# Four wide products that nobody reads, ahead of each head's scores in an eight-core decoder step

## The chip, the cores and the metric

The kernel runs on the 8 cores of one Trainium2 chip. One program runs on every core with its own inputs; no core waits for another. The metric is the device time of the slowest core in microseconds. Before the change it is 1151.38 us, the median of 3 runs (1148.8 to 1151.6).

## What is computed

One inference step of a two-layer decoder for a prompt of 512 positions and 8 samples of one position each (samples read a paged cache of 1024 positions). Every layer is a half-step SwiGLU feed-forward block, a token mixer, and a second half-step feed-forward block, each followed by a residual and a layer norm. The first layer's mixer, the one that matters here, has 8 forgetting-attention heads and 8 retention heads of 64 dimensions:

```
s = einsum('bqhd,bkhd->bhqk', q, k) * (HEAD_DIM ** -0.5)
s = s + (cq[..., None] - ck[..., None, :])        # cumulated log forget gates
s = where(mask, s, -inf); p = softmax(s); of = einsum('bhqk,bkhd->bqhd', p, v)
qk = einsum('bihd,bjhd->bhij', qf, kf) * dmask     # retention, decayed
y  = concat([of, silu(gr) * head_norm(ret)]) @ w_out
```

## The kernel before

**Work per core.** Each core owns 64 prompt positions plus a halo of 2 and two sample slots, 68 rows in all (`ROWS`). Up to the even mixer's keys and values it computes all 512 columns for itself; from there on only its 68 rows. The weights stream from HBM in chunks of 1 MB (`raw<-w_all`, line 492). ScalarE rounds each chunk to a high part (`w_hi`, line 1117), VectorE makes the low part (`w_lo`, line 1368), and every product is three TensorE matmuls, high by high, low by high, high by low (`parts`, lines 706 to 711). The three-part products run in the fast 32-bit type (`fp32r`, one instruction each); a plain float32 product shows as two instructions.

**Attention.** Lines 929 to 982 on TensorE. Each core has 68 query rows against 512 keys. `fox_scores(h)` (lines 931 to 937) makes head h's scores in bank `h % 2` of the accumulation memory: three products of 64 rows (`kf_hi`, `kf_lo` by `qf_hi`, `qf_lo`), then two of 8 rows (`neg_head` by `c_hi`, `c_lo`, lines 936 and 937) that subtract the key's cumulated gate. It waits first until the mask has been added to the scores two heads back (`masked`), which frees the bank, and until the low keys are there. Heads 0 and 1 are scored ahead of the loop. The loop body for head h then issues, in this order: the retention scores (line 950, 64 rows), the turning of the softmax numerators (line 956, waits for the exponentials `exp_made`), `fox_scores(h + 2)` where h is under 6, the product with the values (line 974, 128 rows, waits for `probs_copied`), and the retention products (line 978 with 128 rows, waits for `decayed`; line 980 with 64 rows).

**The other engines in the loop.** VectorE (lines 1652 to 1688) multiplies the retention scores by the decay (1656), adds the mask and takes the maximum for the next head (`masked_scores`, 1646 and 1648), and in heads 0 to 3 multiplies and sums the samples' pages of keys (1666 and 1667, two pairs a head). ScalarE copies the turned numerators (1258) and takes the next head's exponential (1250). GpSimd fetches the samples' value pages once the key pages have been read (645). SyncE's queue waits for the last scores before it loads one more weight chunk (lines 616 and 617), for the last decay (618) and for the last retention product (620) before one more each.

**After the loop.** The prompt's retention state (line 991, 32 instructions of 128 rows), the samples' values (1000), the placing and turning of the results (1005, 1011), then the output product of the mixer and the remaining feed-forward and mixer blocks.

**Products for the clock that are there already.** In `turn_row` (lines 1044 and 1045), ahead of each later block's turning, the kernel issues 16 products of 128 rows by 512 columns (`WARM = 16`) whose result is overwritten.

Of the kernel before, what the change touches and what calls it, by code (L numbers as in the profile page):

```python
# [37 lines left out]
ROWS = PR + SLOTS  # L38
# [22 lines left out]
FIRST = 4  # L61
RAW_RING = 4
UP = PR + TAPS * SLOTS
WARM = 16


# [40 lines left out]
def cut_set(c):  # L107

    return c % 2 if c < FREE_FROM else ((1, 0, 2)[(c - FREE_FROM) % 3])
# [161 lines left out]
def build_step(nc, a, out):  # L271
# [7 lines left out]
    with ExitStack() as ctx:  # L279
# [9 lines left out]
        def put(name, shape, at, dt=F32):  # L289
            return nc.alloc_sbuf_tensor_at(name, shape, dt, offset=at)  # L290

        def row_of(at, sizes):

            tiles = {}
            for name, (shape, *dt) in sizes.items():
                tiles[name] = put(name, shape, at, *dt)
                at += (4 * int(np.prod(shape[1:])) + 31) // 32 * 32
            return tiles, at
# [56 lines left out]
        for u, part in enumerate((  # L355
# [25 lines left out]
        kf_hi = put("kf_hi", [128, 4, COLS], R_ADA, F32R)  # L381
# [16 lines left out]
        c_sb, up, z, z_tap, mixed = row_of(R_TMP, {  # L398
            "c_sb": ([ROWS, 512],), "up": ([128, KT, UP],), "z": ([128, 4, UP - HALO],), "z_tap": ([128, 4, UP - HALO],),
            "mixed": ([128, 4, ROWS],)})[0].values()  # L400

        ps = ctx.enter_context(nc.psum_tensor("ps", [128, 8, 512], F32))

        def cst(name, rows=128):
            return const[0:rows, CONST[name][0]:CONST[name][1]]
# [14 lines left out]
        def turned_bank(b):  # L420
            return ps[:, b, 0:4 * ROWS].rearrange("p (t c) -> p t c", t=4)
# [7 lines left out]
        def ev(name):  # L429
            if name not in named:  # L430
                named[name] = ctx.enter_context(nc.semaphore(name))
            return named[name]
# [272 lines left out]
        def _(pe):  # L705
            def parts(into, left, right, first, final):

                (l_hi, l_lo), (r_hi, r_lo) = left, right
                for step, (l, r) in enumerate(((l_hi, r_hi), (l_lo, r_hi), (l_hi, r_lo))):
                    mm = pe.matmul(into, l, r, start=first and step == 0, stop=final and step == 2)  # L710
                return mm
# [219 lines left out]
            def fox_scores(h):  # L931
                pe.wait_ge(*((ev("masked"), h - 1) if h >= 2 else (ev("q_wide_made"), h + 1)))
                pe.wait_ge(ev("kf_lo_made"), h // 2 + 1)
                r, m = half_of(h), h // 2
                parts(ps[0:ROWS, h % 2, :], (qf_hi[r, m, :], qf_lo[r, m, :]), (kf_hi[r, m, :], kf_lo[r, m, :]), True, False)
                pe.matmul(ps[0:ROWS, h % 2, :], neg_head[:, h, :], c_hi[:, :], start=False, stop=False)
                pe.matmul(ps[0:ROWS, h % 2, :], neg_head[:, h, :], c_lo[:, :], start=False, stop=True).then_inc(ev("scored"), 1)

            pe.wait_ge(ev("c_copied"), 2)
            pe.wait_ge(ev("own_cut"), 2)  # L940
            pe.wait_ge(ev("q_slot_made"), SLOTS)
            fox_scores(0)
            fox_scores(1)
            for h in range(NH):
                pe.wait_ge(*((ev("decayed"), h - 1) if h >= 2 else (ev("v_wide_made"), 1)))
# [12 lines left out]
                if h + 2 < NH:  # L958
                    fox_scores(h + 2)
# [19 lines left out]
                for s in range(SLOTS):  # L979
                    mm = pe.matmul(ps[0:ROWS, 7, columns], q_slot[half_of(h), s, h // 2, :], new_state[half_of(h), s, h // 2, :],  # L980
                                   start=False, stop=s == SLOTS - 1)
# [14 lines left out]
            for s in range(SLOTS):  # L996
                pe.wait_ge(ev(f"v_in{s}"), 16)
                for g in range(KEYS):
                    u = g % 4
                    mm = pe.matmul(ps[32 * u:32 * u + 32, 4 + s, :], p_pad[:, s, g, :], pages[:, s, g, :] if g < RUN else v_new[:, s, :],  # L1000
                                   start=g < 4, stop=g > KEYS - 5)
# [38 lines left out]
            def turn_row(n):  # L1040

                c = AT["in", n, 0, 0]
                pe.wait_ge(ev("lo_dve"), c + 1)
                for u in range(WARM):
                    pe.matmul(ps[0:ROWS, 6, :], h_hi[:, u % KT, :], w_hi[cut_set(c)][:, 512 * (u % 4):512 * (u % 4) + 512], start=True, stop=True)
# [297 lines left out]
        def _(dve):  # L1343
# [30 lines left out]
            def link(instruction):  # L1374
                chained[0] += 1
                instruction.then_inc(ev("chained"), 1)

            def rest():

                dve.wait_ge(ev("chained"), chained[0])  # L1380

            def chain(instruction):
                link(instruction)
                rest()
# [414 lines left out]
            for n in range(EVEN + 1, NSUB):  # L1799
# [27 lines left out]
                else:  # L1827
# [3 lines left out]
                    def convolve(half):  # L1831
# [4 lines left out]
                        link(dve.tensor_copy(up[:, tiles, 0:PR], turned_bank(bank)[:, :, 0:PR]))  # L1836
                        link(dve.tensor_copy(up[:, tiles, PR + 2:UP:TAPS], turned_bank(bank)[:, :, PR:ROWS]))
                        rest()
                        chain(dve.tensor_scalar(up[:, tiles, 0:HALO], up[:, tiles, 0:HALO], cst("halo_live"), None, ALU.mult))
                        n_out = UP - HALO  # L1840
                        wide = lambda j: conv_w[:, j, tiles].unsqueeze(2).to_broadcast([128, 4, n_out])
                        chain(dve.tensor_tensor(z[:, :, :], up[:, tiles, 2:UP], wide(2), ALU.mult))
                        for j in (1, 0):
# [96 lines left out]
```

## Time and profile before

| | us |
|---|---|
| median of 3 runs, slowest core | 1151.38 |
| the profiled execution: its time | 1154.16 |
| its span, first to last instruction, slowest core (core 1) | 1152.4 |
| spans of the other seven cores | 1136.4 to 1146.5 |

The profile is of one execution, on its slowest core. All views have times in microseconds from the start of the span. A matmul's duration in a row includes the time that its result takes to come out, so that rows on TensorE overlap: the step from one start to the next is what an instruction costs in a row of them. `PEclk` is the clock granted to TensorE as a share of 2.4 GHz; it has two levels, 1.00 (2.4 GHz) and 0.50 (1.2 GHz), and a number in between is a stretch with both.

### The profile page before, as it was taken

How to read it: one execution, taken by the hardware profiler on the slowest of the kernel's cores; microseconds unless marked ns; L12 is line 12 of the kernel's file. 1: busy time of each engine (PE TensorE's matmuls, PEld its weight loads, DVE VectorE, ACT ScalarE, POOL GpSimd, SP SyncE). 2: the span in 40 equal slices, each digit the busy share in tenths (PEclk: the TensorE clock that was granted, in tenths of full speed). 3: DMA queues.
4: the chain of work that ended last, by engine and by line, in shares of the span. 5: the costliest groups of instructions: out<-in, count | busy, mean ns of one | idle time of the engine just before them, and what ended most of it. 6: DMA issues, size and time to landing. Idle time of an engine off the chain costs nothing.

```text
span 1152.4 us, 11870 instructions; the slowest of 8 cores (1136.4 to 1152.4 us)
## 1 busy us (share of the span) xinstructions
PE 1052.3 (91%) x4788; PEld 682.3 (59%) x4788; DVE 715.1 (62%) x759; ACT 431.3 (37%) x410; POOL 53.7 (5%) x54
## 2 busy tenths in 40 slices
PE   5689899999999999984999889989998999979995
PEld 1256566866667766763788447845655665545663
DVE  0445555265554555447351668379989989879886
ACT  1122122112221122212323451137776775745773
POOL 0200000000000000006300020000000000000000
PEclk9889899999999999996999875599999999989998
DMA  6898887267784287371313652589999999997970
GB/s 195 299 343 246 285 290 280 80 221 288 285 291 194 76 294 293 116 259 48 106 74 110 212 218 82 175 289 297 342 343 334 345 341 338 334 357 228 339 285 10
DMA packets 41627, 274.90 MB, mean 239 GB/s; under 512 B 6184, under 2 KB 6824, under 8 KB 10340
## 3 DMA queue, kind: packets, MB, share of 16 engines
q1 hardware_dynamic: 39332, 261.50, 64.9%
q0 software_dynamic: 2240, 12.63, 3.4%
q8 instruction: 38, 0.62, 0.2%
q14 instruction: 17, 0.14, 0.1%
HBM read 272.67 MB, written 1.44 MB: 238 GB/s over the span
## 4 chain that ended last, share of the span: by engine, by line
PE 75%; DVE 12%; DMA 5%; ACT 4%; issue 2%; SPq 1%; POOL 1%; DVEq 0%; ACTq 0%
PE ps L710 59%; PE ps L731 6%; DVE w_lo L1368 3%; ACT w_hi L1117 2%; DMA ada_w<-w_ada 2%; DMA e_lnb<-ln_b 1%; PE ps L950 1%; DMA const<-t_const 1%; PE ps L1025 1%; PE ps L755 1%; PE ps L974 1%; POOL h_rows L662 1%; PE ps L740 1%; PE ps L978 1%; DVE x L1753 1%
## 5 line engine op out<-in xcount | busy, mean ns | idle before, releaser
L1368 DVE TENSOR_TENSOR w_lo<-raw,w_hi 128x2048 fp32r<-128x2048 f32 x162 | 370.4, 2291 | 277.3 <-ACT w_hi L1117 276.4
L1117 ACT ACTIVATE w_hi<-raw 128x2048 fp32r<-128x2048 f32 x166 | 317.3, 1912 | 315.9 <-PE ps L710 310.1
L710 PE MATMUL ps<-w_hi,h_hi 128*68 128x512 f32 (+1 forms) x416 | 167.1, 402 | 11.9 <-DVE w_lo L1368 8.6
L710 PE MATMUL ps<-w_hi,h_lo 128*68 128x512 f32 (+1 forms) x416 | 165.5, 398 | 0.0
L710 PE MATMUL ps<-w_lo,h_hi 128*68 128x512 f32 (+1 forms) x416 | 165.4, 398 | 0.0
L710 PE MATMUL ps<-h_hi,w_hi 128*128 128x512 f32 x384 | 159.2, 415 | 1.4 <-DVE h_lo L1407 1.4
L710 PE MATMUL ps<-h_lo,w_hi 128*128 128x512 f32 x384 | 151.4, 394 | 0.0
L710 PE MATMUL ps<-h_hi,w_lo 128*128 128x512 f32 x384 | 151.1, 394 | 0.0
L710 PEld LDWEIGHTS ps<-h_hi,w_hi 128*128 128x128 f32 x384 | 73.0, 190 | 69.4 <-issue 54.5
L710 PEld LDWEIGHTS ps<-w_hi,h_hi 128*68 128x68 f32 (+1 forms) x416 | 63.3, 152 | 45.8 <-DVE w_lo L1368 10.9
L731 PE MATMUL ps<-ada_w,cond_act 128*32 128x512 f32 x576 | 81.7, 646 | 4.3 <-DMA ada_w<-w_ada 4.2
L710 PEld LDWEIGHTS ps<-w_lo,h_hi 128*68 128x68 f32 (+1 forms) x416 | 63.2, 152 | 34.1 <-issue 1.0
L710 PEld LDWEIGHTS ps<-h_lo,w_hi 128*128 128x128 f32 x384 | 73.0, 190 | 16.6
L710 PEld LDWEIGHTS ps<-w_hi,h_lo 128*68 128x68 f32 (+1 forms) x416 | 63.4, 153 | 30.7 <-issue 1.2
L710 PEld LDWEIGHTS ps<-h_hi,w_lo 128*128 128x128 f32 x384 | 73.3, 191 | 13.4
L710 PE MATMUL ps<-w_hi,g_hi 128*128 128x512 f32 x176 | 68.6, 390 | 0.2
L710 PE MATMUL ps<-w_lo,g_hi 128*128 128x512 f32 x176 | 68.5, 389 | 0.0
L710 PE MATMUL ps<-w_hi,g_lo 128*128 128x512 f32 x176 | 68.5, 389 | 0.0
L710 PE MATMUL ps<-w_hi,hid_hi 128*68 128x512 f32 x148 | 60.2, 407 | 3.8 <-DVE hid_lo L1852 2.7
L710 PE MATMUL ps<-w_hi,hid_lo 128*68 128x512 f32 x148 | 59.9, 405 | 0.0
L710 PE MATMUL ps<-w_lo,hid_hi 128*68 128x512 f32 x148 | 59.7, 404 | 0.0
L1158 ACT ACTIVATE silu_big<-ps 128x512 f32<-128x512 f32 x22 | 13.1, 597 | 94.4 <-PE ps L710 94.4
(285 smaller groups left out, 1036.6 us busy)
## 6 DMA issues: line engine op xcount, KB each, us to landing
raw<-w_all SPq DMA_DIRECT2D x166, 1024.0 KB, 11.9
ada_w<-w_ada SPq DMA_DIRECT2D x72, 1024.0 KB, 7.7
x<-x_in SPq DMA_DIRECT2D x4, 512.0 KB, 8.9
m_lng<-ln_g POOLq DMA_DIRECT2D x5, 272.0 KB, 5.3
m_lnb<-ln_b POOLq DMA_DIRECT2D x5, 272.0 KB, 9.5
m_gate<-mods POOLq DMA_DIRECT2D x5, 264.0 KB, 4.6
decay<-t_decay SPq DMA_DIRECT2D x1, 1088.0 KB, 7.8
order<-t_order SPq DMA_DIRECT2D x1, 1024.0 KB, 5.8
```

Source lines behind the costliest of these rows:

```text
L662: pool.tensor_tensor(row, x[:, j, w], (e_scp if j else e_sc0)[:, w], ALU.mult).then_inc(ev("scaled"), 1)
L710: mm = pe.matmul(into, l, r, start=first and step == 0, stop=final and step == 2)
L731: mm = pe.matmul(into[32 * u:32 * u + 32, :], cond_act[:, i % 2 * 4 + u, :], ada_w[i % ADA_RING][:, u, :], start=i % 2 == 0 and (u > 0 or ...
L740: mm = pe.transpose(ps[:, bank + half, t * 128:(t + 1) * 128], h_rows[n][j % len(h_rows[n])][:, (4 * half + t) * 128:(4 * half + t + 1) * ...
L755: mm = pe.matmul(ps[:, 2 * (g % 2) + u, :], cst(sel), ada_sums[g % 2][:, :], start=True, stop=True)
L950: mm = pe.matmul(ps[:, 4 + h % 2, j * ROWS:(j + 1) * ROWS], kr_t[half_of(h), h // 2, j * 128:(j + 1) * 128], qr_t[half_of(h), h // 2, :], ...
L974: mm = pe.matmul(ps[0:ROWS, 6, columns], probs_t[h % 2][:, j, :], vf_tok[:, j, columns], start=j == 0, stop=j == TT - 1)
L978: pe.matmul(ps[0:ROWS, 7, columns], ret[h % 2][:, j, :], vr_tok[:, j, columns], start=j == 0, stop=False)
L1025: pe.matmul(into, h_hi[:, 4 * q + t, :], part, start=q == 0 and t == 0 and half == 0, stop=False)
L1117: act.activation(w_hi[cut][:, :], raw[slot][:, :], ACT.Identity).then_inc(ev("hi_done"), 1)
L1158: act.activation(silu_big[:, u, :], ps[:, first_bank + 2 * u, :], ACT.Silu).then_inc(ev("silu"), 1)
L1368: dve.tensor_tensor(w_lo[cut][:, :], raw[slot][:, :], w_hi[cut][:, :].bitcast(F32), ALU.subtract).then_inc(ev("lo_dve"), 1)
```

## The change

A constant `HOT = 4`, and a loop in `fox_scores`: behind its two waits and ahead of the scores, four products of all 128 rows of `qf_hi[:, 0, :]` (68 columns) with `kf_hi[:, 0, :]` (512 columns). They go to the bank that the scores are about to go to, each with `start=True` and `stop=True`, so that the first score product, which has `start=True` as well, overwrites them. Nothing waits for them by name, and no wait, transfer or buffer changes. There are 32 of them, four for each of the eight heads.

```diff
 UP = PR + TAPS * SLOTS
+HOT = 4
 WARM = 16
...
                 pe.wait_ge(ev("kf_lo_made"), h // 2 + 1)
                 r, m = half_of(h), h // 2
+                for u in range(HOT):
+                    pe.matmul(ps[0:ROWS, h % 2, :], qf_hi[:, 0, :], kf_hi[:, 0, :], start=True, stop=True)
                 parts(ps[0:ROWS, h % 2, :], (qf_hi[r, m, :], qf_lo[r, m, :]), (kf_hi[r, m, :], kf_lo[r, m, :]), True, False)
```

## Rows read from the trace of the kernel before

**Rows 1.** The page: span, and the granted clock in 40 slices of the span.

```profile
span 1152.4 us, 11870 instructions; the slowest of 8 cores (1136.4 to 1152.4 us)
...
PEclk9889899999999999996999875599999999989998
```

**Rows 2.** Span and mean granted clock of the cores, the two slowest.

```profile
core 1: 1152.4 us, clock 0.936
...
core 6: 1146.5 us, clock 0.933
```

**Rows 3.** Stretches: length; PE, PEld, DVE, ACT, POOL busy; clock; DMA share; GB/s.

```profile
682.60:684.60 2.00, 2.00 (x9) 0.85 (x8) 1.93 (x9) 0.50 (x2) 0.00 (x0) 1.00 0.26 81
684.80:689.40 4.60, 3.23 (x11) 2.07 (x10) 4.57 (x12) 3.25 (x5) 0.00 (x0) 0.50 0.19 73
689.50:741.10 51.60, 51.11 (x282) 37.80 (x282) 31.95 (x44) 8.98 (x23) 1.91 (x2) 0.50 0.32 115
741.50:746.00 4.50, 4.50 (x22) 4.50 (x23) 3.89 (x10) 0.63 (x1) 0.00 (x0) 0.50 0.84 264
746.20:756.00 9.80, 9.17 (x60) 3.52 (x59) 3.46 (x6) 2.65 (x5) 2.12 (x4) 1.00 0.65 174
```

**Rows 4.** TensorE in order of time, 682 to 748: start, us, what, idle before.

```profile
682.61 0.45 PE L710 MATMUL ps<-kf_hi,qf_hi 64*68 64x512 f32 x1
...
684.06 0.44 PE L710 MATMUL ps<-kf_hi,qf_hi 64*68 64x512 f32 x1
...
686.05 1.97 PE L950 MATMUL ps<-qr_t,kr_t 64*128 64x68 f32 x8
689.48 0.68 PE L956 MATMUL ps<-const,probs 68*128 68x68 f32 x4 [1.45 <-ACT probs L1250]
...
696.54 0.71 PE L956 MATMUL ps<-const,probs 68*128 68x68 f32 x4
697.18 0.69 PE L710 MATMUL ps<-kf_hi,qf_hi 64*68 64x512 f32 x1
697.67 0.62 PE L710 MATMUL ps<-kf_hi,qf_lo 64*68 64x512 f32 x1
698.10 0.62 PE L710 MATMUL ps<-kf_lo,qf_hi 64*68 64x512 f32 x1
...
699.70 1.17 PE L974 MATMUL ps<-vf_tok,probs_t 128*68 128x64 f32 x8
...
701.71 0.37 PE L980 MATMUL ps<-new_state,q_slot 64*68 64x64 f32 x1
...
703.62 0.71 PE L956 MATMUL ps<-const,probs 68*128 68x68 f32 x4
...
741.50 6.02 PE L991 MATMUL ps<-vr_tok,kr_tok 128*128 128x128 f32 x32
```

**Rows 5.** The chain of work that ended last, 681 to 689: start, us, what.

```profile
681.20 4.84 DMA out_k<-kf_own
...
688.52 0.82 ACT probs L1250 x2
```

**Rows 6.** VectorE in order of time, one head of the loop.

```profile
696.64 0.44 DVE L1656 TENSOR_TENSOR ret<-ps,decay 128x272 f32<-128x272 f32 x1 [1.53 <-PE ps L950]
...
701.95 1.22 DVE L1667 TENSOR_REDUCE s_past<-pages 128x16 f32<-128x1024 f32 x1
```

**Rows 7.** TensorE in order of time, two places behind attention.

```profile
768.27 3.87 PE L1045 MATMUL ps<-w_hi,h_hi 128*68 128x512 f32 x16
...
1026.78 0.69 PE L710 MATMUL ps<-w_hi,hid_hi 128*68 128x512 f32 x1 [2.67 <-DVE hid_lo L1852]
```

**Rows 8.** Stretches later on, with the columns of rows 3.

```profile
1026.80:1032.50 5.70, 5.70 (x14) 3.14 (x15) 4.41 (x2) 3.29 (x3) 0.00 (x0) 0.50 0.87 318
1033.00:1037.00 4.00, 4.00 (x19) 2.34 (x17) 2.79 (x2) 2.77 (x2) 0.00 (x0) 1.00 1.00 375
...
757.00:860.00 103.00, 99.76 (x444) 59.82 (x445) 92.10 (x83) 70.07 (x60) 2.05 (x4) 0.98 0.94 324
```

## The prediction

> **What bounds the kernel now.** I read the page first. Its row of granted clock is at 9 or 10 tenths nearly everywhere and sinks to 5 in one place, just past the middle of the span [rows 1]; that is attention, the place of the change. The spans of the cores come next: core 1 is the slowest by 5.9 us [rows 2], so it sets the time and is the core I follow. Then the stretches. From 689.5 to 741.1, the head loop, TensorE is busy for 51.11 of 51.60 us, all of it at clock 0.50, that is 1.2 GHz; VectorE is busy for 31.95 us and ScalarE for 8.98 [rows 3]. TensorE is the bound of the loop, and it has half a microsecond of idle time in which something could hide.
>
> TensorE in order of time shows the shape of a head: the turning starts at 696.54 and the next head's at 703.62, so a head takes 7.08 us. The scores take 2.52 us of it (697.18 to 699.70), and they step by 0.49 and 0.43 us a product [rows 4]. At the full clock, where heads 0 and 1 were scored ahead of the loop, a whole set of five took 1.45 us (682.61 to 684.06) [rows 4]. VectorE idles 1.53 us ahead of its work for this head and then runs from 696.64 to 703.17 [rows 6]: a second limit of 6.5 us a head lies right below the first, for as long as VectorE reads pages of keys (heads 0 to 3).
>
> Just ahead of the loop the chain does not run over TensorE. It goes over a transfer that lands at 686.04 and ends in the first exponential at 688.52 [rows 5]; TensorE idles 1.45 us for it, until 689.48 [rows 4].
>
> **What the change adds.** There are 32 products of 128 rows by 512 columns, in the type that costs one instruction. Nothing is removed or moved, and no wait or transfer is added. So two numbers are to be found: what a product costs, and whether the clock changes.
>
> *Price of a product.* The nearest rows at half clock are the score products, equally wide: 0.43 and 0.49 us from start to start, 0.46 on average [rows 4]. Four cost 1.84 us; the ends are 4 x 0.43 = 1.72 and 4 x 0.49 = 1.96. At the full clock the kernel's own 16 products of no use take 3.87 us, 0.24 each [rows 7], so four cost 0.97 us.
>
> *Heads 2 to 7.* Their sets are issued inside the loop, between the turning and the scores, where TensorE waits for nothing. At half clock all of it is on the path: 6 x 1.84 = 11.0 us, between 10.3 and 11.8.
>
> *Heads 0 and 1.* Their eight products come ahead of the loop, at 682.6. The first exponential does not come later for them: it starts at 688.52, 4.5 us after head 0's scores have made way for head 1's at 684.06 [rows 4, 5], and what holds it is the transfer. They have the 1.45 us of idle time as cover. Eight at the full clock cost 1.9 us, eight at half clock 3.7 us, so 0.5 to 2.2 us stick out. Against that, the clock fell at about 684.7 [rows 3]; if the wide products hold it up for a while, the second set of scores and the 1.97 us of retention scores [rows 4] run faster, which can win back all of it. Less than nothing is excluded, since the exponential does not come earlier. I take 0.4 us, near the low end, because the clock is still full when they start.
>
> *What becomes late.* Queued behind the products are each head's scores, then the value and retention products. VectorE needs head h + 1's scores only after its work on the decay of head h, and they were made a head earlier. The decay waits 1.8 us longer for the retention scores, and the fetches of the value pages come later by as much for each head passed. The three weight chunks whose loads wait for the last scores, the last decay and the last retention product move with them. The DMA share is 0.32 in the loop and 0.84 behind it [rows 3], and these transfers are needed behind the loop's end, which moves too. I cost this at nothing; if the cover were gone, one late chunk would cost some 2 us.
>
> *Behind the loop.* The retention state's 6.02 us [rows 4] run mostly at half clock, and the clock is back up at about 746 [rows 3]. When it rises again can shift by a microsecond or so either way; 0. From 757 to 860 TensorE is busy for 99.76 of 103 us [rows 8], so a delay is not made up there.
>
> *Sum.* 11.0 + 0.4 = **11.4 us**. The profiled execution had 1154.16 us with a span of 1152.4, 2.8 us above the median; it would become 1165.6. Against the median of 1151.38 the time is **1162.8 us**.
>
> **Does the clock rise?** This decides the sign. The loop shows that a busy engine alone does not get it: 51.11 of 51.60 us, and 0.50 throughout [rows 3]. What came before the rises is in the rows: 128-row products without a break, for 4.5 us ahead of the rise at 746 (the retention state) [rows 3, 4], and for 5.7 us ahead of the one at 1033 [rows 7, 8]. In the loop the longest run of 128-row work is the value and retention products, 2.0 us (699.70 to 701.71) [rows 4], and eight of those raised nothing. The four new products are 1.84 us of 128-row work, with products of 68 rows before them and of 64 and 8 rows behind. They are nearest to the run that did not help, and they do not join it: 2.5 us of scores stand in between. I take no rise. The Trainium skill speaks for the change here: "TensorE: Matmul & The Clock Gate", in "Why this matters for your kernels", says that an engine kept busy without pause gets its full clock. The trace does not agree for this loop, 51.11 busy microseconds of 51.60 at 0.50 [rows 3]. By that rule the added work would complete the case for the full clock and the result would be the first rival's, faster; the sum above goes by the row.
>
> **Rivals.**
> - *The clock rises and stays, in all heads* (10%). For it: the products are of the kind that did raise it, and heads 0 and 1 start at the full clock. Against it: the run of 2.0 us that did nothing. Price: heads 0 to 3 become VectorE's, 6.5 us instead of 7.08, 2.3 us in all. Without the score products' 2.52 us, half of a head's 7.08 us less them is 2.3; with 1.45 for the scores and 0.97 for the new products a head takes 4.7 us at best and about 5.0 with fixed parts. Heads 4 to 7 so save about 2.2 each, 9 us, and the retention state 2.3 us of its 6.02. Together 13.6 us: **1137.8 us**. It decides from the point where a head's wide work is enough to lift the clock, and it must do so on the slowest of eight cores.
> - *It rises in some heads and falls back* (10%). While VectorE is the limit TensorE idles, and it fell at 684.7 in mixed work of this kind although TensorE was busy for 2.00 of 2.00 us just before [rows 3]. A core that catches it for half the heads comes out even; eight cores differ, and the slowest sets the time: about **1156 us**, 1150 to 1160.
> - *Nothing can be measured* (4%), if the products were swallowed by idle time. Against it: there is half a microsecond of it [rows 3]. **1151.8 us**.
> - *Dearer than forecast* (6%): 1.96 us in each of six heads, 2.2 us for heads 0 and 1, and a clock that rises 2 us later behind the loop give 16 us: **1167.4 us**.
>
> **How the numbers follow.** The forecast has the other 70%: no rise, 9.5 to 13.5 us more, 1161 to 1165. The predicted time is its middle. For the range, 1154 to 1167 takes in the forecast, most of the middle rival and the dear one up to its middle; left out are the full rise, the unmeasurable case and a tail, under 2 in 10. About 0.3%, 3.5 us, is what a measurement can tell from no change. Faster by more: 10% and a fifth of the second rival, 0.12. Within: 4% and a little, 0.05. Slower: 0.83.
>
> **What would show it.** In the profile of the changed kernel: four products of 128 rows ahead of each set of scores, about 0.43 us from start to start in the loop; the clock 0.50 over the whole loop; 8.9 us from one turning to the next for heads 1 to 6, against 7.08; the first turning at nearly the same distance from the first scores (6.9 us) as before; the retention state starting about 11 us later, and every later stage of its old length. I am wrong if the loop shows a clock near 1.00, a head of 6.5 us with TensorE waiting for VectorE, or an end that moved less than the retention state's start.

## The result and the profile after

The changed kernel takes **1160.95 us** (median of 4 runs, 1158.85 to 1167.15), the kernel before, run beside it on the same chip, 1150.49 us (median of 4). The ratio is 1.0096, with a 95% interval of 1.0071 to 1.0121: 11.0 us slower, between 8.2 and 13.9. The forecast was 11.4 us more. The eight runs from e_half on were made on two other chips, on which cores 4 to 7, or all eight, were slowed in every execution, in the profiled ones outside attention only; they have no ratio and are read by their attention stage and, on the first of the two chips, by the time of cores 0 to 3.

The profiled execution took 1160.01 us. The page of its slowest core, core 7: the span, and the granted clock in 40 slices, which answer to [rows 1].

```profile
span 1158.2 us, 11934 instructions; the slowest of 8 cores (1137.9 to 1158.2 us)
...
PEclk9889999999999999986999975599999999999998
```

The instructions are 64 more than before: 32 products and their 32 weight loads. The row of the clock has its dip in the same place. But the core of the page is one of eight, and this time the others are not like it. Spans and mean clocks of the cores, four of the eight, for [rows 2]:

```profile
core 1: 1142.5 us, clock 0.954
core 2: 1137.9 us, clock 0.942
...
core 6: 1158.0 us, clock 0.933
core 7: 1158.2 us, clock 0.936
```

Core 7's stretches, with the columns of [rows 3]: from its first new product to the first turning, then the head loop up to the retention state.

```profile
680.00:686.80 6.80, 6.74 (x28) 3.47 (x27) 6.04 (x20) 3.80 (x7) 0.00 (x0) 0.89 0.22 78
686.90:749.10 62.20, 61.71 (x307) 42.32 (x307) 32.75 (x45) 9.11 (x23) 1.91 (x2) 0.50 0.27 93
```

The loop has become 10.3 us longer (62.3 us from the first turning to the retention state; before, 52.0 us, from 689.48 to 741.50 [rows 4]). It is still at 0.50 from end to end, and there is still half a microsecond of idle time in it. Core 7's TensorE in order of time:

```profile
679.99 1.13 PE L937 MATMUL ps<-kf_hi,qf_hi 128*68 128x512 f32 x4
...
685.03 1.71 PE L953 MATMUL ps<-qr_t,kr_t 64*128 64x68 f32 x8
686.90 0.69 PE L959 MATMUL ps<-const,probs 68*128 68x68 f32 x4 [0.16 <-ACT probs L1253]
687.34 1.96 PE L937 MATMUL ps<-kf_hi,qf_hi 128*68 128x512 f32 x4
689.22 0.69 PE L711 MATMUL ps<-kf_hi,qf_hi 64*68 64x512 f32 x1
...
695.67 0.71 PE L959 MATMUL ps<-const,probs 68*128 68x68 f32 x4
...
749.18 5.93 PE L994 MATMUL ps<-vr_tok,kr_tok 128*128 128x128 f32 x32
```

The four products (line 937) stand between turning and scores, and one head takes 8.77 us from turning to turning (686.90 to 695.67), 8.79 in the heads behind it. Ahead of the loop, the wait for the exponential has shrunk from 1.45 to 0.16 us, and the first turning comes 6.91 us after the first product; before, it came 6.87 us after the first score (682.61 to 689.48 [rows 4]). Core 7's chain of waits there:

```profile
678.93 4.53 DMA out_k<-kf_own
...
685.94 0.82 ACT probs L1253 x2
```

It is the chain of [rows 5]: the exponential starts 5.95 us after the first product (679.99), where it started 5.91 us after the first score. Eight added products are hidden behind it. These are two cores of two executions; over all eight the distance from the first product to the first turning is 6.2 to 7.5 us, where it was 6.5 to 8.3 us before.

From the retention state to the end core 7 takes 409.0 us; core 1 took 410.9 before. So the sum over the two slowest cores is: attention starts 2.6 us earlier (679.99 for 682.61, which differs from core to core and run to run), 0.0 up to the first turning, +10.3 in the loop, -1.9 behind it, together the 5.8 us between the spans (1158.2 and 1152.4). The profiled execution of before lies 3.7 us above the 1150.49 and that of after 0.9 us below the 1160.95; with both, the 5.8 become the 10.5 us between the medians. Only the 10.3 us of the loop are an effect of the change; the other terms lie within what cores and executions differ by anyway.

**Four of the cores do something else.** Cores 1 to 4 go through the loop in 48.5 to 51.3 us, faster than the 52.0 of before; cores 0, 5, 6 and 7 take 62.3. Core 1's stretches, same columns: its first three heads, the next one and a half, the rest of the loop.

```profile
683.10:698.00 14.90, 14.89 (x123) 9.88 (x123) 14.66 (x18) 3.12 (x8) 0.97 (x1) 1.00 0.03 7
698.00:706.00 8.00, 6.28 (x50) 4.14 (x50) 7.86 (x9) 2.14 (x6) 0.00 (x0) 0.99 0.65 252
706.00:731.50 25.50, 25.01 (x138) 18.36 (x137) 9.92 (x20) 3.85 (x10) 0.94 (x1) 0.50 0.45 159
```

And core 1's TensorE in order of time:

```profile
681.93 1.11 PE L953 MATMUL ps<-qr_t,kr_t 64*128 64x68 f32 x8
...
683.11 0.44 PE L959 MATMUL ps<-const,probs 68*128 68x68 f32 x4
683.35 1.10 PE L937 MATMUL ps<-kf_hi,qf_hi 128*68 128x512 f32 x4
...
688.01 0.47 PE L959 MATMUL ps<-const,probs 68*128 68x68 f32 x4
...
702.85 0.70 PE L981 MATMUL ps<-vr_tok,ret 128*68 128x64 f32 x8 [0.74 <-DVE ret L1659]
...
705.09 0.44 PE L959 MATMUL ps<-const,probs 68*128 68x68 f32 x4 [0.49 <-ACT probs L1253]
705.34 1.53 PE L937 MATMUL ps<-kf_hi,qf_hi 128*68 128x512 f32 x4
706.80 0.69 PE L711 MATMUL ps<-kf_hi,qf_hi 64*68 64x512 f32 x1
```

A head takes 4.90 us (683.11 to 688.01), clock 1.00. Then TensorE catches up with VectorE, whose decay comes every 6.43 us: core 1's VectorE.

```profile
683.07 0.44 DVE L1659 TENSOR_TENSOR ret<-ps,decay 128x272 f32<-128x272 f32 x1
...
689.51 0.43 DVE L1659 TENSOR_TENSOR ret<-ps,decay 128x272 f32<-128x272 f32 x1
...
702.36 0.43 DVE L1659 TENSOR_TENSOR ret<-ps,decay 128x272 f32<-128x272 f32 x1
```

TensorE is busy for 6.28 of 8.00 us there, and in the set of products at 705.34 the clock falls (1.53 us for four, 1.10 before it; the scores at 706.80 are at the half clock). It does not come back in the loop. Cores 2, 3 and 4 lose it as directly behind a wait of 0.50, 0.49 and 0.75 us. Core 2:

```profile
690.74 0.52 PE L959 MATMUL ps<-const,probs 68*128 68x68 f32 x4 [0.50 <-ACT probs L1253]
691.01 1.95 PE L937 MATMUL ps<-kf_hi,qf_hi 128*68 128x512 f32 x4
```

A wait stands before each of the four falls; that it is the cause was not tested, and not every wait ends so (core 1 waited 0.49 us ahead of the turning at 698.67 and kept the clock). What separates the four from the others lies just ahead of the loop: the clock falls within the retention scores (line 953) on cores 0, 5, 6 and 7, which take 1.71 to 1.81 us there, and does not on cores 1 to 4, with 1.10 or 1.11 us. It is not the length of the wait that follows: core 2 waited 0.66 us for its first exponential and kept the clock, core 7 0.16 us and had lost it. The metric takes the slowest core, so what cores 1 to 4 win is not in it. That is no accident of this one execution: in all four the slowest core had a mean clock of 0.936 or 0.937, while another had 0.949 to 0.954. And the mean of the eight spans rose by 4.1 us (1142.4 to 1146.5), about as much as the mean of the eight loops (52.0 to 56.2).

### The profile page after: what moved, and what is told of

It reads as the page before. It is cut to its first block, busy times and chain, and to the rows that moved or that the text cites. A ratio compares the mean times of both kernels' runs of the same rounds, so it can differ in the third digit from the quotient of the medians.

```text
span 1158.2 us, 11934 instructions; the slowest of 8 cores (1137.9 to 1158.2 us)
## 1 busy us (share of the span) xinstructions
PE 1051.0 (91%) x4820; PEld 682.0 (59%) x4820; DVE 715.5 (62%) x759; ACT 431.3 (37%) x410; POOL 53.9 (5%) x54
## 4 chain that ended last, share of the span: by engine, by line
PE 72%; DVE 13%; DMA 5%; ACT 4%; issue 2%; SPq 2%; POOL 1%; DVEq 0%; ACTq 0%
PE ps L711 57%; PE ps L732 6%; DVE w_lo L1371 4%; ACT w_hi L1120 2%; DMA ada_w<-w_ada 2%; DMA e_lnb<-ln_b 1%; PE ps L953 1%; PE ps L937 1%; DMA mods<-mod_row 1%; PE ps L977 1%; POOL h_rows L663 1%; PE ps L756 1%; DMA const<-t_const 1%; PE ps L741 1%; PE ps L981 1%
## 5 line engine op out<-in xcount | busy, mean ns | idle before, releaser
L732 PE MATMUL ps<-ada_w,cond_act 128*32 128x512 f32 x576 | 78.9, 623 | 9.6 <-DMA ada_w<-w_ada 9.6
```

Source lines behind the costliest of these rows:

```text
L732: mm = pe.matmul(into[32 * u:32 * u + 32, :], cond_act[:, i % 2 * 4 + u, :], ada_w[i % ADA_RING][:, u, :], start=i % 2 == 0 and (u > 0 or ...
```

## The experiments

**The theories.** After the result two things were to be settled. Is the loss just the price of 24 products at half clock on cores that never get the full one? And what decides whether a core has the full clock: where the products stand, how many they are, how many rows they use, or only that the engine is busy? No experiment leaves any of the kernel's own computation out; all of them change only the products of no use. The measurements first, in one table; "loop" is the time from the first turning to the retention state, "head" that from one turning to the next in the steady part, and the clock is the mean over the loop, each over the eight cores. In the last column "cores 0 to 3" is the slowest of these four cores, the median of the executions, less that of the kernel before on the same chip (1148.1 us).

| kernel | products a head | head, us | loop, us | clock | time against before |
|---|---|---|---|---|---|
| before | 0 | 7.09 | 52.0 | 0.50 | 1 |
| after | 4 | 8.79, four cores from 4.90 up | 62.3, 48.5 to 51.3 | 0.50, 0.65 to 0.73 | 1.0096 [1.0071, 1.0121] |
| e_late | 4, heads 2 to 7 | 8.79 | 62.3 | 0.50 | 1.0073 [1.0050, 1.0097] |
| e_early | 4, heads 0 and 1 | 7.09, first 5.72 to 7.09 | 50.7 to 52.1 | 0.50 to 0.52 | 0.9988 [0.9967, 1.0008] |
| e_two | 2 | 7.94 | 57.1 to 57.2 | 0.50 | 1.0034 [1.0017, 1.0050] |
| e_seven | 7 | 5.61 | 40.1 to 41.7 | 0.96 to 1.00 | 0.9859 [0.9832, 0.9887] |
| e_half | 4 of 64 rows | 8.79 | 62.3 | 0.50 | cores 0 to 3: +11.2 us |
| e_seven_half | 7 of 64 rows | 10.07 | 70.0 | 0.50 | cores 0 to 3: +21.3 us |
| e_seven_narrow | 7 of 128 rows, 8 columns | 5.65 | 39.8 to 40.2 | 1.00 | cores 0 to 3: -12.2 us |
| e_ten | 10 | 6.29 | 43.8 to 45.4 | 0.96 to 1.00 | cores 0 to 3: -6.5 us |
| f_six | 6 | 5.39, two cores first 8.8 to 9.7 | 39.8 to 41.5, 47.4, 51.9 | 0.96 to 1.00, 0.78, 0.70 | none |

**Only inside the loop** (e_late).

```diff
-                for u in range(HOT):
+                for u in range(HOT if h >= 2 else 0):
```

> The four products only for heads 2 to 7, none for heads 0 and 1. Theory A (my forecast, made more exact by the changed kernel's trace: a product costs 0.43 us at half clock, and those ahead of heads 0 and 1 decide on each core whether the clock is still full when the loop begins): without them every core enters the loop at half clock as before, all eight keep 0.50, a head takes 8.79 us, and the time is 6 x 1.70 = 10.2 us above before, with all cores alike: 1161 us. Theory B (the in-loop products raised the clock on the four cores that gained): some cores show a clock above 0.5 in the loop all the same.

The loop stretch of its slowest core, core 3:

```profile
686.70:748.80 62.10, 61.61 (x307) 42.25 (x307) 32.59 (x45) 9.11 (x23) 1.91 (x2) 0.50 0.27 99
```

All eight cores now do what core 7 did: 8.79 us a head, 62.3 us in all, 0.50. The time is 8.4 us above before (5.8 to 11.2 by the interval), which holds the 10.3 us of the stage. So the loop's products carry the whole loss, and on their own they give no core the full clock: it has fallen before they start, as before the change.

**Only ahead of the loop** (e_early).

```diff
-                for u in range(HOT):
+                for u in range(HOT if h < 2 else 0):
```

> The four products only for heads 0 and 1. Theory A: they hide in the idle time ahead of the first exponential; in the loop nothing wide is added, so a clock still full at its start falls within the first head or two. Time within 3 us of before (1148 to 1154), heads of 7.09 us from the third on. Theory B: with no products in the loop no difference at all and a clock of 0.50 from the first head.

The loop stretch of its core 0:

```profile
683.90:734.50 50.60, 50.10 (x283) 37.63 (x283) 32.04 (x44) 9.09 (x23) 1.91 (x2) 0.52 0.33 121
```

No difference that can be measured. The eight early products hold the full clock until the first head of the loop on five cores (that head takes 5.72 to 6.56 us there, 7.06 and more on the others), and then every core is at 0.50. Neither half of the change alone keeps the clock in the loop; the four cores of the changed kernel had both.

**Two products** (e_two) **and seven** (e_seven).

```diff
-HOT = 4
+HOT = 2
```

> Two products for every head instead of four. Theory A: half the price, 6 x 0.85 = 5.1 us, and hardly any core enters the loop at full clock: 4 to 7 us above before, 1155 to 1158 us. Theory C (any product of this width keeps the clock up): no slower than before on most cores.

The loop of its slowest core, core 0:

```profile
684.60:741.70 57.10, 56.61 (x295) 39.61 (x296) 32.42 (x44) 9.10 (x23) 1.92 (x2) 0.50 0.29 108
```

A head takes 7.94 us, 0.85 more than the 7.09 of before, and 0.85 less than with four. The price is linear in the number, 0.425 us a product, and in the loop there is nothing else in it: 5.1 us of stage, and 3.9 us (2.0 to 5.8) of time, just below the 4 to 7 that were expected. The clock is at half on all eight cores.

```diff
-HOT = 4
+HOT = 7
```

> Seven products for every head. Theory A with its dose: a longer run of 128-row products both keeps the clock over the wait ahead of the loop and brings it back in the loop once it has fallen. All cores near clock 1.00 in the loop, a head 0.23 x 3 = 0.7 us dearer than the 4.9 us that four products take at full clock, heads 0 to 3 in part held by VectorE's 6.4 us: 7 to 13 us below before, 1138 to 1144 us. Rival D (price only, the clock can't be had reliably): at half clock 42 products x 0.43 = 17.9 us above before, 1168 us on the slowest core.

Core 0, the loop and the stretch behind it:

```profile
685.40:725.50 40.10, 39.02 (x326) 26.88 (x325) 32.39 (x45) 9.10 (x23) 1.91 (x2) 1.00 0.37 134
725.60:732.00 6.40, 6.40 (x61) 4.47 (x65) 3.88 (x10) 2.97 (x5) 1.52 (x3) 1.00 0.88 319
```

and its TensorE in order of time:

```profile
685.42 0.47 PE L959 MATMUL ps<-const,probs 68*128 68x68 f32 x4
685.69 1.78 PE L937 MATMUL ps<-kf_hi,qf_hi 128*68 128x512 f32 x7
...
691.03 0.46 PE L959 MATMUL ps<-const,probs 68*128 68x68 f32 x4
...
725.55 3.82 PE L994 MATMUL ps<-vr_tok,kr_tok 128*128 128x128 f32 x32
```

With seven the clock is full on every core, up to one head on three of them that took 7.12 to 7.19 us. The sign turns round: 16.2 us faster than before (13.0 to 19.4), median 1137.3 us. **This version beats both kernels.** The mean of the eight spans fell by 12.5 us (1142.4 to 1129.9); of that, 11.2 lie between the first product and the retention state (47.5 to 49.1 us, 58.5 to 60.3 before), and 0.9 from there to the end (409.7 to 408.9 us on average), although the retention state's own 6.02 us [rows 4] have become 3.82. That accounts for some 12 of the 16.2 us; the rest is not seen in the stages and stays open (the interval begins at 13.0). The gain is larger than the expectation had it, and one reason is that VectorE did not become the bound: the forecast's first rival and the expectation had it at 6.4 to 6.5 us a head. Its decay still comes every 6.4 us, TensorE's head takes 5.61. The retention products that wait for the decay stand 3.97 us behind the turning in a head, and this slack pays for the first four heads; only the fifth shows it (6.12 us).

**Rows or columns or busy time.** Next, the same numbers of products with only 64 rows (e_half with four, e_seven_half with seven), and seven of 128 rows with 8 columns of the held operand in place of 68 (e_seven_narrow).

```diff
-                    pe.matmul(ps[0:ROWS, h % 2, :], qf_hi[:, 0, :], kf_hi[:, 0, :], start=True, stop=True)
+                    pe.matmul(ps[0:ROWS, h % 2, :], qf_hi[r, m, :], kf_hi[r, m, :], start=True, stop=True)
```

> Four products for every head as in the change, equally many and equally wide (512 columns), but of 64 rows (the head's own) instead of 128. They take TensorE as long. Theory A (what keeps the clock up is work that uses all rows, not time in which TensorE is busy): no core enters the loop's later heads at full clock, all eight at 0.50 with 8.8 us a head, so none gains and the time is 10 to 13 us above before, 1161 to 1165 us; the cores' spans lie closer together than with the change. Theory E (busy time is what counts): the same picture as the change, about four cores with clocks of 0.6 to 0.7 in the loop.

Core 0's loop:

```profile
678.00:740.10 62.10, 61.61 (x307) 43.52 (x307) 32.70 (x45) 9.10 (x23) 1.91 (x2) 0.50 0.26 98
```

The same 8.79 us a head as with 128 rows at half clock, and on none of the eight cores anything else, nor on the eight of its repeat (f_half). With four products of 128 rows four of eight cores had kept the clock; with 64 rows none of 16 did. What is different in the edit is the rows.

e_seven_half is the same edit with `HOT = 7`.

> Seven products of 64 rows for every head. Theory A: half clock in the loop on every core and the full price, 6 x 3.0 = 17.9 us and 1 to 3 us for heads 0 and 1: 1169 to 1173 us. Theory E: as seven products of 128 rows, 1137 us.

Core 0's loop, and one set of its products:

```profile
683.80:753.70 69.90, 69.41 (x326) 47.75 (x326) 32.87 (x45) 9.10 (x23) 1.92 (x2) 0.50 0.24 88
```

```profile
684.44 3.25 PE L937 MATMUL ps<-kf_hi,qf_hi 64*68 64x512 f32 x7
```

The kernel e_seven_half issues the same instructions as e_seven, with half the rows. TensorE is busy for 69.41 of 69.90 us, with seven products without a break in each of the first six heads, and the clock stays at 0.50 on all eight cores. A head takes 10.07 us, 2.98 more than 7.09, again 0.425 a product. On cores 0 to 3 the time rose by 21.3 us; 18.0 of them are the loop, and some 2 the products ahead of it, which no longer hide (8.5 to 10.5 us from the first product to the first turning, 6.5 to 8.3 before).

```diff
-                    pe.matmul(ps[0:ROWS, h % 2, :], qf_hi[:, 0, :], kf_hi[:, 0, :], start=True, stop=True)
+                    pe.matmul(ps[0:8, h % 2, :], qf_hi[:, 0, 0:8], kf_hi[:, 0, :], start=True, stop=True)
```

> Seven products of 128 rows by 512 columns for every head, but against 8 stationary columns instead of 68, so each puts out 8 rows of the bank and does an eighth of the multiplications. Theory A (rows and streamed columns count, the stationary columns do not): as the seven full products, all cores near clock 1.00 and 1137 us, 10 to 16 us below before. Theory F (the number of multiplications counts): half clock as with 64 rows, about 1170 us.

Core 0's loop and one set:

```profile
673.00:712.70 39.70, 39.03 (x325) 25.06 (x325) 32.21 (x45) 9.10 (x23) 1.91 (x2) 1.00 0.41 137
```

```profile
673.26 1.82 PE L937 MATMUL ps<-kf_hi,qf_hi 128*8 128x512 f32 x7
```

With all 128 rows and 8 of the 68 columns the clock is at 1.00 on all eight cores. It ran on the same chip as e_seven_half, so the chip is not what makes the difference between 64 and 128 rows. It was run a second time, on another chip (f_narrow).

> Seven products of 128 rows against 8 stationary columns for every head, timed again on a whole undisturbed chip if there is one. On the four undisturbed cores of its first run the stage from the first of these products to the retention state took 45.8 us against 58.5 to 60.3 before. Theory A: 12.8 to 14.5 us below before, 1136 to 1139 us, level with or a little below seven full products. Rival: what attention gains is given back behind it, where the weights' transfers fill the DMA engines: less than 8 us.

Its loop took 40.1 to 41.4 us, clock 0.96 to 1.00, with one head of about 7.1 us on four of the cores: the same as e_seven. The 45.8 us that its expectation names run from the first score behind the first seven products; from the first product, as for the 58.5 to 60.3 of before, it is 47.5 us, in e_seven_narrow and here (48.6 to 49.5 on the four cores with a long head). Its two forecasts of the time could not be told apart on that chip; e_seven_narrow's cores 0 to 3 (12.2 us below before) speak for the first.

**How many.** `HOT = 10` (e_ten) and `HOT = 6` (f_six).

> Ten products for every head. Theory A: the clock is full on all cores as with seven; three more products cost 0.65 to 0.7 us a head at full clock, of which heads 2 to 7 have six on the path less what VectorE's limit hides: 2 to 5 us above seven, 1139 to 1143 us, still below before. Theory G (more products also raise the clock somewhere that seven did not): as fast as seven or faster.

```profile
675.90:719.50 43.60, 42.95 (x343) 29.27 (x343) 32.50 (x45) 9.10 (x23) 1.91 (x2) 1.00 0.35 121
```

This is core 0's loop: full clock, and longer than e_seven's. A head takes 6.29 us, 0.68 more for three products, 0.23 each, and the whole from the first product to the retention state 52.6 us where it was 47.5. One core in eight lost the clock for one head (7.89 us). The repeat on another chip (f_ten) had 6.29 us a head and 52.5 to 52.7 us on all cores. So ten lost the clock on one core in 16, and seven on three of the eight in e_seven and on four of the 16 in e_seven_narrow and f_narrow, each time for one head; whether ten hold it more surely these few executions do not settle, but the 5 us that three more products a head add are more than a head at half clock costs (1.5 us).

> Ten products for every head, timed again. On the undisturbed cores of its first run the stage took 52.6 to 54.1 us against 47.5 to 49.1 with seven. Theory A: 5 us above seven, 1141 to 1144 us, 8 to 10 us below before.

> Four products of 64 rows for every head, timed again. On all cores of its first run a head took 8.79 us at half clock and the stage 68.6 to 70.3 us. Theory A: 10 to 12 us above before, 1161 to 1164 us, no more than the change itself costs, whose slowest core is one that gained nothing either.

> Six products of 128 rows and 68 columns for every head. Theory A: with six the clock can still fall on a core when TensorE waits for VectorE, and takes longer to come back than with seven; a head is 0.23 us cheaper. Between four and seven, with cores that differ: 4 to 13 us below before, 1139 to 1148 us. Rival (the dose is a straight line from four at 1161 to seven at 1137 on the slowest core): 1145 us.

The executions of f_six give no time to set against its forecast of 1139 to 1148 us. Six of the cores ran at 5.39 us a head, at 0.96 to 1.00, where no wait for VectorE lengthened it (to 6.43 at most). Two lost it in the loop's first set, behind waits of 0.35 and 0.99 us for the exponential. Core 0 of f_six, its loop up to 700 and from there on:

```profile
678.50:700.00 21.50, 21.50 (x96) 13.41 (x96) 15.45 (x19) 3.64 (x9) 0.97 (x1) 0.52 0.21 72
700.00:725.70 25.70, 25.05 (x223) 17.87 (x222) 17.01 (x27) 5.46 (x14) 0.94 (x1) 1.00 0.43 151
```

and its TensorE:

```profile
687.70 2.81 PE L937 MATMUL ps<-kf_hi,qf_hi 128*68 128x512 f32 x6
690.44 0.69 PE L711 MATMUL ps<-kf_hi,qf_hi 64*68 64x512 f32 x1
...
697.36 2.79 PE L937 MATMUL ps<-kf_hi,qf_hi 128*68 128x512 f32 x6
700.07 0.44 PE L711 MATMUL ps<-kf_hi,qf_hi 64*68 64x512 f32 x1
```

The set at 687.70 raised nothing, the scores behind it still took 0.69 us; behind the set at 697.36 they took 0.44, and the clock stayed up to the end of the loop. On core 1 the rise came one head later. Four other cores lost it for one head (6.91 to 6.96 us) and had it back in the next. With four products, the 24 sets in the loops of the changed kernel's cores 0, 5, 6 and 7 never brought it back. Two or three heads at 9 us and more, on a core that happens to be the slowest, take away most of what six wins, and seven had at most one head in part at half clock (7.1 to 7.2 us). This mixture was seen on one chip alone.

## Why the prediction was right, and where it was not

**The bound of the loop and the price.** TensorE bounds the slowest core's loop, the products stand on its path, and the price was 0.425 us each: 1.70 us a head where 1.84 was taken (8.79 less 7.09). In the set itself the step is 0.47 us (687.34 to 689.22, a quarter), close to what was taken; but the set starts 0.44 us behind the turning, where the scores started 0.64 us behind it (696.54 to 697.18 [rows 4]), and this the forecast had left out. Six heads cost 10.2 us, where 11.0 stood in the sum and 10.3 was its low end. e_late shows this term alone, and e_two half of it.

**Heads 0 and 1.** 0.4 us were taken and 0.0 measured. The chain over the transfer and the exponential hides them as described, and the clock's part in it came out as weighed: it stood at 0.89 in the stretch of core 7 where core 1 had 0.65 before (682.60 to 689.40; the clock fell at about 684.7 [rows 3]), and the retention scores took 1.71 us instead of 1.97.

**Nothing late behind the loop.** From the retention state to the end the cores took 409.0 to 411.4 us, before 409.0 to 410.9. The moved chunks and page fetches cost nothing.

**The clock.** "I take no rise" came true to the letter: on no core did four products bring back a clock that had fallen. What failed is what was concluded from it, "the clock 0.50 over the whole loop", which held on the slowest core and on three others and not on cores 1 to 4. The argument asked only whether four products can bring the clock back, and not whether they can hold it where it is still full. On cores 1 to 4 the early products carried it to the loop and the loop's own held it for three or four heads, down to 4.90 us each, until it fell behind a wait for VectorE or the exponential. That is near the second rival's mechanism, with the clock falling where TensorE idles; what kept it out of the time is that each of the four executions had cores of both kinds, and the slowest, which sets the time, was of the other kind each time. The second rival says that eight cores differ and the slowest sets the time; the forecast itself took all cores alike, so that for half of them it is right only because they do not count. Why a core belongs to the one or the other kind stays open: no experiment moved the place at which the clock falls.

The rule that was weighed: the Trainium skill, "TensorE: Matmul & The Clock Gate", "Why this matters for your kernels", has an engine kept busy without pause at its full clock. This trace does not agree: 61.71 of 62.20 us at 0.50 on core 7, and 69.41 of 69.90 us in e_seven_half. Followed as advice, to add work on TensorE for the clock, it costs time with two and four products of 128 rows and with four and seven of 64, and pays with seven and ten of 128 rows (e_seven, e_seven_narrow, e_ten).

**The first rival** named the right end for the wrong number. A clock that rises and stays was put at 1137.8 us; seven products gave 1137.3. The sum behind the figure was not right in its parts: it had heads 0 to 3 at VectorE's 6.5 us, and they took 5.61; it had four products in a head, not seven. That the two times agree is luck.

**Sum and time.** 11.4 us were forecast and 11.0 measured (8.2 to 13.9); 10.3 of them are seen in the loop of the slowest core, and the rest lies within the interval. The absolute time, 1162.8 us, was 1.85 us too high, 0.9 of it since the kernel before had itself 1150.49 us in the runs of the comparison, for 1151.38.

## What to carry to other kernels

Products issued for the clock have a price that is certain and a gain that is not: read the clock of every core, since here the slowest of the eight had the price without the gain. Try the number on both sides, as the time need not move one way: here two cost 3.9 us, four 11.0, seven won 16.2, and ten gave back about 5 of it in the stage. Give such products all 128 rows, and begin them before the clock has fallen: with four a head only cores that entered the loop at the full clock gained anything. Seven in the loop alone were not tried.

## What the runs showed of the hardware

- **Rows, not busy time.** Seven products of 64 rows a head: 0.50 for 70.0 us on all eight cores, with TensorE busy for 69.41 of 69.90 us on core 0. Seven of 128 rows: 0.96 to 1.00 on all eight cores, and the same with 8 columns of the held operand instead of 68.
- **Holding the clock and bringing it back are two things.** Four products a head held the full clock on four cores that still had it, for three to four heads; on the four that had lost it they never brought it back. Six brought it back on the two cores that had lost it in the first set, behind the third and the fourth.
- **Behind short pauses the clock fell with four, and it also fell without any.** On cores 1 to 4 a wait of 0.49 to 0.75 us came just ahead of the fall (on core 1 waits of 0.74 and 0.49 us, in a stretch with TensorE busy for 6.28 of 8.00 us); on core 7 it fell within the retention scores, in a stretch with TensorE busy for 6.74 of 6.80 us. With seven a head, e_seven's core 0 was busy for 39.02 of 40.10 us, waited up to 0.49 us at a time, and kept it. That a pause causes the fall is not shown.
- **A product of 512 columns costs 0.425 us at the half clock**, the same with 64 as with 128 rows (8.79 us a head with four of either), **and 0.22 to 0.25 us at the full one** (4.90, 5.39, 5.61 and 6.29 us a head with four, six, seven and ten of 128 rows).
